# Norms handed across the stage edges of a two-block transformer kernel, with the next weights fetched ahead

### What does this kernel compute?

```python
def first_block(x, ...):
    h = x
    for l in range(DEPTH):                       # DEPTH = 2
        u = rmsnorm(h, attn_norm[l])
        h = h + hybrid_mixer(u, ...)
        u = rmsnorm(h, mlp_norm[l])
        h = h + jnp.square(jax.nn.relu(u @ w_up[l])) @ w_down[l]
    return rmsnorm(h, final_norm)

def layer_norm(x, g, b):
    xf = x.astype(jnp.float32)
    mu = jnp.mean(xf, axis=-1, keepdims=True)
    var = jnp.mean(jnp.square(xf - mu), axis=-1, keepdims=True)
    return ((xf - mu) * lax.rsqrt(var + LN_EPS) * g + b).astype(x.dtype)

def hybrid_layer(x, ...):                        # the second block runs it twice
    h = x @ w_in
    ...                                          # stick-breaking, MLA and RWKV mixers -> mix
    x = layer_norm(DEEPNORM_ALPHA * x + mix, ln1_g, ln1_b)
    u_act, u_gate = jnp.split(x @ ffn_w_up, 2, axis=-1)
    hid = jax.nn.gelu(causal_depthwise_conv(u_act, ffn_conv_w, ffn_conv_b), approximate=False) * u_gate
    return layer_norm(DEEPNORM_ALPHA * x + hid @ ffn_w_down, ln2_g, ln2_b)
```

### What was edited?

The second block's edges are rebuilt in the manner of the first block's. The stage that applied the final norm is removed: its masks are loaded in the last MLP stage, and the scale and shift of a norm are copied to a small tile (for the final norm the shift is zero), which the next stage applies. The second block's first two slabs and its parameters are fetched and split in the stage before. The second layer norm takes its mean with part of the chunks added on GpSimd, its variance by token sums, and its inverse per token; the last layer's scale and shift are applied in the store stage, chunk by chunk. In the MLP the part of the down product that is ordered output by output shrinks from 4 hidden tiles to 2, and in the second block such a part is new. At the very start the sums wait for the small constants alone. What is left out below is renaming, two tiles' new places and the moved copies of the masks.

```diff
+        def fetch_next2(sy, layer, room):
+
+            sy.wait_ge(S["kept_prm"], 1)
+            sy.dma_start(prm[:, 0:N_P2], d["prm2"][layer:layer + 1].rearrange("a p c -> p (a c)")).then_inc(S["ahead"], 16)
+            sy.wait_ge(*room)
+            for i in range(AHEAD):
+                sy.dma_start(WP_raw[:, i, :], d["w2"][layer:layer + 1, SLABS2[i], :, 0:2048].rearrange("a p c -> p (a c)"))\
+                  .then_inc(S["ahead"], 16)
+
+        def next_hi2(act, i):
+
+            act.wait_ge(S["ahead"], 16 * (AHEAD + 1))
+            nc.scalar.activation(WP_hi[:, i, :], WP_raw[:, i, :], ACT.Copy).then_inc(S["next_hi"], 1)
+
+        def next_lo2(dve, i):
+
+            dve.wait_ge(S["next_hi"], i + 1)
+            nc.vector.tensor_tensor(WP_lo[:, i, :], WP_raw[:, i, :], WP_hi[:, i, :].bitcast(F32), ALU.subtract)\
+              .then_inc(S["next_lo"], 1)
...
-                sy.dma_start(cst[:, C1_CAUSAL:N_C1], d["cst1"][:, C1_CAUSAL:N_C1]).then_inc(landed[1], 16)
-                sy.wait_ge(landed[1], 32)
+                sy.dma_start(cst[:, C1_CAUSAL:N_C1], d["cst1"][:, C1_CAUSAL:N_C1]).then_inc(landed[2], 16)
+                sy.wait_ge(landed[2], 16)
             @block.tensor
             def _(pe, jobs=jobs):
                 b = bank_to_fill(pe, jobs, "sum")
-                pe.wait_ge(landed[1], 32)
+                pe.wait_ge(landed[1], 16)
...
-            LATE = 4
+            LATE = 4 if layer < DEPTH - 1 else 12
...
+                    room = S["slab_used"], 1 + (HF // 2 - 1) + (5 if layer < DEPTH - 1 else 6)
                     if layer < DEPTH - 1:
                         sy.wait_ge(S["normed"], DC)
-
-                        sy.wait_ge(S["slab_used"], 1 + (HF // 2 - 1) + 5)
+                        sy.wait_ge(*room)
                         fetch_next(sy, layer + 1)
+                    else:
+                        for c in (slice(0, C1_ID), slice(C2_CAUSAL, N_C2)):
+                            sy.dma_start(cst[:, c], d["cst2"][:, c]).then_inc(loaded, 16)
+                        fetch_next2(sy, 0, room)
...
-                        for k in range(HF // 2 - LATE // 2 * hf):
+                        for k in range(HF // 2 - hf):
...
-                        for t in range(HF - LATE, HF):
+                        for t in range(HF - 2, HF):
...
-                    pe.wait_ge(S["sq_used"], DC - 2)
+                    pe.wait_ge(S["sq_used"], DC - 3)
                     token_sum(pe, b, 0, sq_sum)
-                    pe.wait_ge(S["squared"], DC)
-                    token_sum(pe, b, DC - 1, squares8[:, DC - 1, :]).then_inc(full[b], 1)
+                    for c in (DC - 2, DC - 1):
+                        pe.wait_ge(S["squared"], c + 1)
+                        m = token_sum(pe, b, c, squares8[:, c, :])
+                    m.then_inc(full[b], 1)
...
-        with nc.Block() as block:
-            @block.sync
-            def _(sy):
-
-                for c in (slice(0, C1_ID), slice(C2_CAUSAL, N_C2)):
-                    sy.dma_start(cst[:, c], d["cst2"][:, c]).then_inc(loaded, 16)
-                sy.wait_ge(loaded, 32)
-
-            @block.gpsimd
-            def _(pool):
-
-                pool.wait_ge(loaded, 32)
-                for c in (C2_RW, C2_RW + P, C2_ND, C2_NO, C2_NDT):
-                    nc.gpsimd.tensor_copy(cst[HD:P, c:c + HD], cst[HD:P, c + HD:c + P])
-                i4 = cst[:, C2_I4:C2_I4 + 512].rearrange("p (k b c) -> p k b c", b=2, c=HD)
-                nc.gpsimd.tensor_copy(i4[0:HD, :, 1, :], i4[0:HD, :, 0, :])
-                nc.gpsimd.tensor_copy(i4[HD:P, :, 0, :], i4[HD:P, :, 1, :]).then_inc(S["k_ready"], 1)
-                pool.wait_ge(S["k_ready"], 1)
-
-            @block.vector
-            def _(dve):
-                for c in range(DC):
-                    nc.vector.scalar_tensor_tensor(h[:, c, :], h[:, c, :], prm[:, P1_FINAL + c:P1_FINAL + c + 1], RSTD,
-                                                   ALU.mult, ALU.mult).then_inc(S["normed"], 1)
-        close_block()
...
+        def apply_kept(c):
+
+            nc.vector.scalar_tensor_tensor(h[:, c, :], h[:, c, :], small[:, NORM_GAIN + c:NORM_GAIN + c + 1], RSTD,
+                                           ALU.mult, ALU.mult).then_inc(S["normed"], 1)
+
+        def shifted_low(eng, ops, c, done):
+
+            eng.wait_ge(S["ln_out"], c + 1)
+            ops.tensor_tensor(u_lo[:, c, :], h[:, c, :], u_hi[:, c, :].bitcast(F32), ALU.subtract).then_inc(done, 1)
...
-                if i < 2:
-                    pe.wait_ge(S["w_lo"], i + 1)
-                else:
+                if i >= AHEAD:
...
-                    sy.dma_start(prm[:, 0:N_P2], d["prm2"][bass.ds(layer, 1)].rearrange("a p c -> p (a c)"))\
-                      .then_inc(loaded, 16)
-                    for i, k in enumerate((*SLABS, S2_V)):
+                    come_ahead(sy)
+                    for i, k in list(enumerate((*SLABS, S2_V)))[AHEAD:]:
...
+                    act.sem_inc(S["w_hi"], AHEAD)
                     for c in range(DC):
-                        nc.scalar.activation(u_hi[:, c, :], h[:, c, :], ACT.Copy).then_inc(S["u_hi"], 1)
-                        if c in (0, 3):
-                            split(int(c == 3))
+                        act.wait_ge(S["normed"], c + 1)
+                        for dst, done in ((u_hi, "u_hi"), (h, "ln_out")):
+                            nc.scalar.activation(dst[:, c, :], h[:, c, :], ACT.Identity,
+                                                 bias=small[:, NORM_SHIFT + c:NORM_SHIFT + c + 1]).then_inc(S[done], 1)
+                            act.wait_ge(S["u_hi"], c + 1)
...
+                    for c in range(0, DC, 2):
+                        shifted_low(pool, nc.gpsimd, c, S["u_lo"])
...
+                        apply_kept(c)
+                        if c % 2 == 0 and c > 0:
+                            shifted_low(dve, nc.vector, c - 1, S["u_lo_dve"])
+                    shifted_low(dve, nc.vector, DC - 1, S["u_lo_dve"])
...
-                    for k in range(FF2 // 2):
+                    for k in range(FF2 // 2 - 1):
...
+                    pe.wait_ge(S["w_lo"], N_LO + N_RING)
+                    pe.wait_ge(S["hidden_kept"], FF2 + 1)
+                    w_hi, w_lo = (w[:, (FF2 // 2 - 1) % 2, :].rearrange("p (k c) -> p k c", c=D) for w in W2[1:])
+                    for n in range(DC):
+                        b = jobs.at["down", n][0]
+                        f = slice(n * P, (n + 1) * P)
+                        for c in range(2):
+                            t = FF2 - 2 + c
+                            m = product3(ps[:, b, :], w_hi[:, c, f], w_lo[:, c, f], hid2_hi[:, t, :], hid2_lo[:, t, :], False, c == 1)
+                        m.then_inc(full[b], 1)
                     b = bank_to_fill(pe, jobs, "mean2")
+                    pe.wait_ge(S["added"], 3 * (DC - 1) + EARLY - 1)
+                    nc.tensor.matmul(ps[:, b, :], ones, hsum2, start=True, stop=False)
+                    for c in range(EARLY, DC):
+                        pe.wait_ge(*read_of(jobs, ("down", c)))
+                        m = nc.tensor.matmul(ps[:, b, :], ones, h[:, c, :], start=False, stop=(c == DC - 1))
+                    m.then_inc(full[b], 1)
+                    b = bank_to_fill(pe, jobs, "var2")
                     for c in range(DC):
-                        pe.wait_ge(*read_of(jobs, ("down", c)))
-                        m = nc.tensor.matmul(ps[:, b, :], ones, h[:, c, :], start=(c == 0), stop=(c == DC - 1))
+                        pe.wait_ge(S["squared"], 2 * DC + c + 1)
+                        m = token_sum(pe, b, c, squares8[:, c, :])
                     m.then_inc(full[b], 1)
-                    ln_pe(pe, "var2", slice(0, L), ln2_room[2], S["squared"], 2 * DC)
+                    token_turn(pe, read_of(jobs, last_in(jobs, 7)))
...
+                    nc.scalar.activation(small[:, 40:41], ones[:, 0:1], ACT.Sqrt)
+                    if layer < DEPTH - 1:
+                        act.wait_ge(S["slab_used"], FF2 // 2 - 1)
+                        for i in range(AHEAD):
+                            next_hi2(act, i)
                     ln_squares(act, 2, slice(0, L), ln2_room)
-                    ln_root(act, "var2", slice(0, L), ln2_room)
-                    ln_shift(act, 2, slice(0, L), P2_LN2B, False)
+                    token_root(act, jobs, "var2")
...
+                    add(hsum2, h, S["h_ready"], 2 * DC, range(1, EARLY), slice(0, L))
...
+                    nc.vector.tensor_copy(small[:, NORM_GAIN:NORM_GAIN + 2 * DC], prm[:, P2_LN2G:P2_LN2G + 2 * DC])\
+                      .then_inc(S["kept_prm"], 1)
                     for n in range(DC):
                         b = bank_filled(dve, jobs, ("down", n))
                         nc.vector.scalar_tensor_tensor(h[:, n, :], h[:, n, :], ALPHA, ps[:, b, :], ALU.mult, ALU.add)\
                           .then_inc(read[b], 1)
-                    for n in range(DC):
```

(100 more changed lines are left out.)

### What does the profiler show before the change?

One profiled execution on the slowest core, in us unless ns is written; L12 is line 12 of the kernel. 1 busy time (PEld: TensorE's weight loads), 2 busy tenths in 40 slices (PEclk: granted clock), 3 DMA queues, 4 the chain that ended last, 5 costly groups with the idle time before them and its releaser, 6 DMA issues. The chain is left out here.

```text
span 3646.0 us, 55671 instructions
## 1 busy us (share of the span) xinstructions
PE 3420.2 (94%) x22956; PEld 2779.8 (76%) x22956; DVE 1649.5 (45%) x2578; ACT 1339.6 (37%) x2023; POOL 963.0 (26%) x627
## 2 busy tenths in 40 slices
PE   7989999999899999999996999899997999899997
PEld 6777787888677768878875758888885768798885
DVE  4886334413249643341312566454423366454423
ACT  4646333313255443332322353343312443343322
POOL 2425001434333330034444341131101332231100
PEclk9999999999999899999998999999998999999998
DMA  3210222222221012222222200213231200112221
GB/s 131 86 35 26 75 100 93 93 93 102 83 93 70 1 54 100 91 93 94 93 91 100 81 1 4 74 56 103 92 103 47 100 12 3 53 59 99 93 103 46
DMA packets 38807, 266.83 MB, mean 73 GB/s; under 512 B 4800, under 2 KB 5184, under 8 KB 7616
## 3 DMA queue, kind: packets, MB, share of 16 engines
q1 hardware_dynamic: 38592, 263.74, 20.4%
HBM read 261.63 MB, written 2.10 MB: 72 GB/s over the span
## 5 line engine op out<-in xcount | busy, mean ns | idle before, releaser
L1366 POOL TENSOR_TENSOR w_lo_f<-raw_f,w_hi_f 128x2048 fp32r<-128x2048 f32 x60 | 277.4, 4623 | 394.1 <-ACT w_hi_f L380 394.1
L392 PE MATMUL ps<-u_hi,w_hi_d 128*128 128x512 f32 (+1 forms) x768 | 289.8, 377 | 6.7 <-POOL u_lo L2716 6.2
L393 PE MATMUL ps<-u_lo,w_hi_d 128*128 128x512 f32 (+1 forms) x768 | 286.8, 373 | 0.0
L394 PE MATMUL ps<-u_hi,w_lo_d 128*128 128x512 f32 (+1 forms) x768 | 286.7, 373 | 0.0
L386 DVE TENSOR_TENSOR w_lo_d<-raw_d,w_hi_d 128x2048 fp32r<-128x2048 f32 x66 | 153.6, 2328 | 266.8 <-ACT w_hi_d L380 266.2
L380 ACT ACTIVATE w_hi_f<-raw_f 128x2048 fp32r<-128x2048 f32 x64 | 122.2, 1912 | 261.0 <-PE ps L394 249.7
L392 PE MATMUL ps<-hid_hi,w_hi_f 128*128 128x512 f32 x512 | 201.8, 394 | 13.3 <-POOL w_lo_f L1366 13.3
L392 PE MATMUL ps<-u_hi,w_hi_f 128*128 128x512 f32 x512 | 202.0, 394 | 8.5 <-POOL u_lo L330 8.5
L394 PE MATMUL ps<-u_hi,w_lo_f 128*128 128x512 f32 x512 | 203.8, 398 | 0.0
L394 PE MATMUL ps<-hid_hi,w_lo_f 128*128 128x512 f32 x512 | 203.7, 398 | 0.0
L393 PE MATMUL ps<-hid_lo,w_hi_f 128*128 128x512 f32 x512 | 203.0, 397 | 0.0
(11 more groups left out here) (419 smaller groups left out, 8432.6 us busy)
## 6 DMA issues: line engine op xcount, KB each, us to landing
raw_d<-in_w SPq DMA_DIRECT2D x70, 1024.0 KB, 4.8
raw_f<-in_w SPq DMA_DIRECT2D x64, 1024.0 KB, 4.8
raw_c<-in_w SPq DMA_DIRECT2D x40, 1088.0 KB, 5.0
raw_a<-in_w SPq DMA_DIRECT2D x36, 1024.0 KB, 4.8
raw_p<-in_w SPq DMA_DIRECT2D x24, 1024.0 KB, 4.9
wo_raw<-in_w SPq DMA_DIRECT2D x4, 1024.0 KB, 6.2
cst<-in_cst SPq DMA_DIRECT2D x1, 2112.0 KB, 8.4
h<-in_x SPq DMA_DIRECT2D x8, 256.0 KB, 4.7
```

Source lines behind the costliest of these rows:

```text
L392: nc.tensor.matmul(out, w_hi, x_hi, start=start, stop=False)
L393: nc.tensor.matmul(out, w_hi, x_lo, start=False, stop=False)
L394: return nc.tensor.matmul(out, w_lo, x_hi, start=False, stop=stop)
L1366: nc.gpsimd.tensor_tensor(WF[2][:, k % 2, :], WF[0][:, k % 2, :], WF[1][:, k % 2, :].bitcast(F32), ALU.subtract).then_inc(S["w_lo"], 1)
```

### How long did it take before?

| what | value |
|---|---|
| median of 3 runs | 3650.15 us (3640.86 to 3650.84) |
| the profiled execution's own time | 3647.98 us |
| its span | 3646.0 us |
| TensorE busy | 3420.2 us (94%) |
| VectorE, ScalarE, GpSimd busy | 1649.5, 1339.6, 963.0 us (45%, 37%, 26%) |
| mean traffic from and to memory | 73 GB/s |

### What happened to the run time?

Faster: a run takes 1.7% less time than it did.

| | before | after |
|---|---|---|
| median, us | 3649.21 (4 runs, 3640.86 to 3650.84) | 3581.14 (4 runs, 3579.88 to 3595.0) |
| ratio of after to before | | 0.9829, 95% interval 0.9808 to 0.985 |
| span of the profiled execution, us | 3646.0 | 3593.0 |
| TensorE busy, us (share) | 3420.2 (94%) | 3427.1 (95%) |

The kernel is faster by 68 us between these medians and by 62 us by the ratio, 55 to 70 us by its interval; the forecast was 45 us, a time of 3604 us within 3588 to 3618.

A forecast was written before the change was run, and what follows sets the result against it. TensorE, busy 94% of the span, was taken to set the pace, with gains where it has no dense product. Edges 8.4 + 16.5 + 14 + 6.5, less 1, told as 45 us, took 3650 to 3604 us, range 3588 to 3618.

The forecast's parts named there:

- GpSimd's sums trailing: MLP tails: the shorter tails let GpSimd's sums trail by about 1 us in each layer.
- the edge between the blocks: First to second block: TensorE's 23.21 us wait before its first product shrinks; net about 16.5 us gained.
- the second block's inner edge: Between the second block's layers: weight wait gone, mean and inverse shorter, variance slower; about 14 us gained.
- the start: Kernel start: first sums need only identity and ones, so can start near 11.3 instead of 19.64; about 8.4 us gained.
- the end: Kernel end: shorter mean and inverse, stores beginning earlier, less slower variance and a barrier; about 6.5 us gained.
- the first block's inner edge: Between the first block's layers: 1 us of tail lost, taken off the sum.
- the like edge inside the first block: Model for the edge between the blocks: with slabs loaded ahead, TensorE waits 4.34 us there.
- one more ScalarE pass: First to second block: the new edge has this extra pass, about 0.6 us.
- the weight wait: Between the second block's layers: TensorE's wait of 22.38 us goes.
- The mean: Between the second block's layers: the mean loses some 3 us.
- the variance: Between the second block's layers: 8.80 us becomes token sums, 13.81 us at the start's rate, taken as about 12 us.
- the shorter inverse: Between the second block's layers: the 3.35 us reciprocal over 512 columns shrinks to under 0.3.

### Why was the prediction wrong?

**The missed step: a wait of 13.3 us inside the first block's MLP.** In the down product, the last hidden tiles are ordered output by output; the change shortened that ordered part from 4 tiles to 2. The forecast took this only as a cost, of about 1 us a layer for GpSimd's sums trailing. It had no term for what the longer part did before: it needed the last two weight slabs at once, with two split buffers in all, and TensorE waited 6.66 and 6.63 us for the last one's split. The profile before listed the wait, "PE ps L392 <- POOL w_lo_f L1366: 13.3, 2, 6.7", and it was not asked what the new order does to it. Setting 4 tiles again in the changed kernel cost 16.9 us (3606.75 against 3589.82 us beside it) and brought both waits back; shortening the part alone in the kernel before gained 12.9 us (3632.45 against 3645.31). Two waits of 6.65 us and twice 1.9 us of products at the lower clock (9 of them 0.43 us apart instead of 0.23, at a granted clock of 0.50) are 17.1 us. With this term the forecast would have stood at 3587 us; the changed kernel took 3581.14 us in the first comparison and 3589.82 us when it was run again. The sum has two slips besides, both far smaller: its terms add to 44.4 us and not 45, and 3650 less 45 is 3605 and not 3604.

**The main cause of the outcome** is that TensorE's stretches without a dense product got shorter: in the two traces by 17.0 us at the edge between the blocks, by 17.1 us in the two MLP tails (waits and slow products behind them), by 8.9 us at the second block's inner edge, 8.1 us at the start and 7.4 us at the end, less 0.5 us at the first block's inner edge, 58 us in all. Measured were 68 us in the first comparison and 55.5 us in the second. The spans of the two traces differ by 53 us: the stretches of dense products between these places took some 5 us longer in the trace after, 3.2 of them in the first layer; why stays open. The tails were tested alone in both directions; at the edge between the blocks, fetching and splitting the second block's slabs late again cost 8.0 us (3597.84 against 3589.82), so the slabs ahead are about half of its 17. The start, the inner edge and the end are read from the traces and were not run alone.

**Right: the start.** The first sums no longer wait for the masks and start at 11.53 us instead of 19.64, where some 11.3 was forecast; the first norm is applied at 28.84 us instead of 36.98, 8.1 us earlier where 8.4 was forecast.

**Right: the edge between the blocks.** TensorE's wait was forecast by the like edge inside the first block (4.34 us) plus one more ScalarE pass; it came to 4.89 us instead of 23.21; 17.0 us gained where 16.5 was forecast.

**Too large: the second block's inner edge, 14 us forecast, 8.9 found.** The forecast gave no size for what stays of the weight wait, so its terms do not add up to the 14. The stretch from the end of the variance's sums to the first product went from 22.38 to 7.19 us, 15.2 us gained. Two terms were mis-sized and took 6.3 us of that back. The mean was to get 3 us shorter; from the last down product to the eviction of the mean it went from 7.40 us (2769.32 to 2776.72) to 8.76 us (2732.05 to 2740.81). Timeline of the kernel after there, GpSimd, VectorE and TensorE:
```profile
2725.14 3.45 POOL L2769 TENSOR_TENSOR hsum<-h 128x512 f32<-128x512 f32 x1 [109.41 <-DVEq L2869]
2725.15 2.29 DVE L465 TENSOR_TENSOR w_lo_p<-raw_p,w_hi_p 128x2048 fp32r<-128x2048 f32 x1
...
2729.03 3.15 DVE L465 TENSOR_TENSOR w_lo_p<-raw_p,w_hi_p 128x2048 fp32r<-128x2048 f32 x1
...
2732.10 3.18 DVE L2866 SCALAR_TENSOR_TENSOR h<-h,ps 128x512 f32<-128x512 f32 x4
2736.27 2.02 PE L2696 MATMUL ps<-hsum,cst 128*128 128x512 f32 x2 [3.83 <-POOL hsum L2769]
```
VectorE splits the two slabs fetched ahead between its evictions of the down product's chunks. The second split ends at 2732.18, so the last four chunks are evicted only from 2732.10 to 2735.28, 3.2 us past the start of the last down product; in the last layer, where no split runs, the last eviction ends 1.1 us past it (3562.58 to 3563.70), and there the mean did shorten, from 7.40 to 3.13 us. TensorE waits 3.83 us for GpSimd's adds of six of the eight chunks. Most of that follows from the late evictions: the last two adds need the chunks evicted by 2732.79 and 2733.62, so even at 1.29 us each they would have ended near 2735.4 (an estimate from these rows) instead of 2736.12. Behind the wait the mean's own products take 4.51 us at a granted clock of 0.62, against 2.81 us at 1.00 in the last layer. The adds are slowed too: GpSimd's first add takes 3.45 us beside a split, and the same add takes 1.29 us in the last layer. The Trainium skill, "GPSIMD Engine Reference", section "1. Specifications", says that GpSimd's interfaces to the core's memory are shared with VectorE and contended by its instructions with two inputs there; 3.45 against 1.29 us agrees with that. That the splits delay the evictions and slow the adds is read from the trace; a run without them was not made.

The other term is the variance, forecast as 12 us. Its token sums came to 13.70 us, and to 12.67 us at the end, against 8.80 us before. By stretch, with the granted clock third from the end:
```profile
2743.00:2757.00 14.00, 13.70 (x64) 13.65 (x64) 3.60 (x7) 4.13 (x8) 0.00 (x0) 0.50 0.01 1
3568.00:3581.00 13.00, 12.61 (x64) 12.52 (x64) 3.50 (x7) 4.16 (x8) 0.00 (x0) 0.54 0.00 1
```
The first of these ran at the lower of TensorE's two levels, and so did most of the second (0.50 from 3572 on). The start's sums, from whose 13.81 us the forecast reasoned, took as long with a granted clock that reads 1.00 in the trace, though dense products behind them run 0.43 us apart (40.39 to 44.66, kernel before), as they do at 0.50 elsewhere; which level the start ran at stays open. What the shorter inverse saves, the sums take back: from the mean's eviction to the norm's application it was 15.84 us before (2776.72 to 2792.56) and is 19.47 us after (2740.81 to 2760.28). The edge's whole gain comes from the last stretch, from the application to the first product, 17.56 us before and 3.65 us after.

**Right in size: the end**, 7.4 us gained where 6.5 was forecast: mean 4.3 us shorter, variance and inverse 2.6 us longer (15.84 to 18.43), and from the application to the end of the span 5.8 us shorter (14.62 to 8.86).

### What carries over to other kernels?

When a change touches the order in which weights are used, go through every wait for a weight buffer in the profile before and ask what the new order does to it; a parameter that looks like tail tuning can hold a wait that no edge shows. A part of a product that needs n buffers at once, with n buffers in all, exposes the whole split of the last one, here 6.7 us of waiting in each layer. Work that is moved ahead to shorten an edge should not stand between the evictions on which that edge's sum depends, nor beside the engine that adds them: the mean took 8.76 us with two splits there and 3.13 us in the last layer, without them.

### What did the runs show of the hardware?

- Token sums of 2 columns kept TensorE busy for 13.70 of 14.00 us at a granted clock of 0.50, 64 records of 0.21 us each; directly behind dense products, at 1.00, 8 such records took 1.02 us (at 974.08), 0.13 us each. Dense products of 512 columns behind a 6.66 us wait ran at 0.50 for 9 products (962.93 to 966.89, kernel before) and then at 1.00.
- A GpSimd add of 128x512 float32 tiles took 1.29 us with no VectorE split beside it, and 3.45 us beside a VectorE subtraction of 128x2048 that took 2.29 us.
- Executions of one kernel lie as far apart as the whole missed step: 3577.28 to 3595.0 us for the changed kernel over 8 runs, 3635.78 to 3654.34 us for the kernel before over 13. The shorter ones have the higher mean granted clock: 0.973 at 3577.28 us and 0.969 at 3595.0 us, 0.969 at 3635.78 us and 0.965 at 3654.34 us.
